# The subtraction of 22 more weight quarters moved from VectorE to GpSimd in a two-layer streaming encoder step

## The chip, the cores and the metric

The kernel runs on one core of a Trainium2 chip. The metric is device time in microseconds (us), as the median of the runs of one kernel. The profile is one more execution, recorded by the hardware profiler. Engine names follow the profile: PE is TensorE (PEld its weight loads), DVE is VectorE, ACT is ScalarE, POOL is GpSimd and SP is SyncE.

## The reference, cut to what matters

One inference step of a two-layer encoder: 512 prompt tokens and 8 streams of 16 new tokens, width 1024, all in float32. Layer 0 runs latent attention and differential attention side by side, layer 1 runs stick-breaking attention. Both layers start with a wide input projection and end with an output projection.

```
h = x @ w_in                                   # layer 0
a = softmax(q1 k1) - lam * softmax(q2 k2)      # differential heads, 4 of them, values 128 wide
o = [o_mla * silu(g_mla), rmsnorm(a @ v) * silu(g_diff)] @ w_out
x = layernorm(alpha * x + o)
q, k, v, g = split(x @ w_in)                   # layer 1, 16 heads of 64
later = reverse_cumsum(log_rem) - log_rem
o = ((exp(log_beta + later) @ v) * silu(g)) @ w_out
x = layernorm(alpha * x + o)
```

## The kernel before

**Two words for one weight.** A projection in float32 is done as three faster matmuls. Each float32 operand is split in a high word (the value rounded to the type fp32r) and a low word (the value minus its high word): high times high, high times low and low times high are summed in PSUM. For the weights, ACT makes the high word with a cast from the staging buffer (line 1414) and another engine makes the low word by a subtraction of two 128x512 tiles in SBUF (`w_lo = stage - w_hi`).

**Sections and quarters.** The weights come as 36 sections, listed by name in SECTIONS in the order of use: A, dv, dk, dq, G and gd (two each), four output sections of layer 0 (out000, out010, out001, out011), then k, v, g and q for each of four stick-breaking groups (k0 to q3), and four output sections of layer 1. A section has four quarters of 128x512, so a quarter has a number n from 0 to 143 (section times 4 plus quarter). Three staging buffers hold the quarters that arrive, and two section slots hold the words. SP loads quarter n + 3 when quarter n has been split.

**One schedule, five queues.** `make_schedule` writes out one list of jobs by hand. Every engine walks the same list, does its own part of each job, in order, and waits on semaphores for the parts of the others. The job `("cvt", n)` is the split of quarter n. The conversions of a section stand beside the jobs that project the section before it, so the fourth quarter is split just ahead of the section's first use. PE waits for each quarter of a section separately, at the first job that uses it (`wait_quarter`, which calls `wait_split`).

**Who subtracts.** DVE makes the low words (line 1641) of 136 quarters. POOL makes those of the 8 quarters of out100 and out110 (line 956), the set POOL_SPLITS. Two semaphores count them: `cvt_done` for DVE and `pool_cvt_done` for POOL.

**What else stands in POOL's queue.** POOL issues the loads of the key caches (line 894 in the differential steps, four descriptors each; line 903 in the stick-breaking steps, eight each), each after DVE has turned the keys before (lines 1747 and 1755). It issues the stores of k and v (lines 972 and 974), and it computes the power of -0.5 for the norms (lines 951 and 964).

**The two stages that the change touches.** In the differential steps (about 205 to 345 us) the sections G and gd are projected and out000 is begun between the attention steps; the attention part needs, from DVE, the row maxima (line 1760), the difference of two softmaxes (line 1787), the key transposes (line 1747) and the copies of turned probabilities (lines 1803 and 1805). In the stick-breaking groups (about 455 to 705 us for the sections k1 to g3), DVE does the scans (line 1771) and the steps around them (lines 1767 and 1773).

Of the kernel before, what the change touches and what calls it, by code (L numbers as in the profile page):

```python
# [55 lines left out]
GROUPS, GH = 4, 4  # L56
# [121 lines left out]
QUARTERS = 4  # L178
SECTIONS = [name + i for name in ("A", "dv", "dk", "dq", "G", "gd") for i in "01"]
# [2 lines left out]
    SECTIONS += [f"{_kind}{_g}" for _kind in ("kvgq" if _g + 1 < GROUPS else "kvqg")]  # L182
SECTIONS += ["out100", "out110", "out101", "out111"]
TWO_SUMS = ("A",)
POOL_SPLITS = range(QUARTERS * (len(SECTIONS) - 4), QUARTERS * (len(SECTIONS) - 2))


def convert(*sections):
# [239 lines left out]
def trunk_kernel(nc, a, out):  # L428
# [9 lines left out]
    def sem(name):  # L438
        return ctx.enter_context(nc.semaphore(name))
# [4 lines left out]
    with ctx:  # L444
# [123 lines left out]
        hi_done, cvt_done = sem("hi_done"), sem("cvt_done")  # L568
        pool_cvt_done = sem("pool_cvt_done")
# [67 lines left out]

        def wait_split(eng, n):

            if n in POOL_SPLITS:  # L640
                eng.wait_ge(pool_cvt_done, n - POOL_SPLITS.start + 1)
            else:
                eng.wait_ge(cvt_done, n + 1 - (len(POOL_SPLITS) if n >= POOL_SPLITS.stop else 0))

        def sums_of(t):

# [87 lines left out]
        def _(sp):  # L734
# [58 lines left out]
            for job in schedule:  # L793
                kind = job[0]
                if kind == "cvt" and 0 < job[1] < QUARTERS * len(SECTIONS) - STAGES:
                    wait_split(sp, job[1])
                    load_quarter(job[1] + STAGES)
# [75 lines left out]
        def _(pool):  # L873
# [33 lines left out]
            for job in schedule:  # L907
# [40 lines left out]
                elif kind == "post":  # L948
                    pool.wait_ge(pow_in, pow_no[job])
                    sums = sums_of(job[1])  # L950
                    nc.gpsimd.tensor_tensor(ss[:, 2, sums], ss[:, 1, sums], minus_half[:, 0:DH], ALU.pow).then_inc(pow_out, 1)
                elif kind == "cvt" and job[1] in POOL_SPLITS:
                    n = job[1]
# [35 lines left out]
        def _(pe):  # L989
# [25 lines left out]
            def wait_quarter(job, sec, quarter):  # L1015

                if units[sec][0] == job:
                    wait_split(pe, QUARTERS * SECTIONS.index(sec) + quarter)
# [583 lines left out]
        def _(dve):  # L1602
# [25 lines left out]
            for job in schedule:  # L1628
                kind = job[0]
                done = drained[where[job][0]] if job in where else None  # L1630
                if job in two_parts_no:
# [3 lines left out]
                    v.tensor_tensor(dst(xT_lo), src, dst(xT_hi).bitcast(F32), ALU.subtract).then_inc(done, 1)  # L1635
                elif kind == "cvt" and job[1] not in POOL_SPLITS:
                    n = job[1]
# [378 lines left out]
```

## Time and profile before

| what | value |
|---|---|
| median of 3 runs | 816.06 us (814.87 to 817.48) |
| the profiled execution, its own time | 814.89 us |
| span of the profiled execution | 813.1 us |
| mean granted TensorE clock | 0.996 of full speed |
| PE, DVE, ACT, POOL busy | 96%, 68%, 48%, 23% of the span |

The span runs from the first to the last instruction of the program; the execution's own time has 1.8 us more around it. A busy share is an average over stages with different limits. The ends of matmuls are modelled in the profile, so the time at which one starts is the firmer number.

### The profile page before, as it was taken

The page shows a single profiled execution, that of the slowest core. Times are in us where ns is not written, and L with a number is a line of the kernel's source. Part 1 is how long each engine was busy: PE and PEld are TensorE (multiplying, and loading weights), DVE is VectorE, ACT ScalarE, POOL GpSimd, SP SyncE. Part 2 cuts the span into 40 slices and gives each one's busy share as a digit, 9 for nine tenths or more (in the row PEclk, how much of TensorE's full clock was granted, in tenths as well). Part 3 has the DMA queues.
Part 4 walks back from the last instruction along what each step waited for, and adds up shares of the span by engine and source line. Part 5 has one row for each costly group of instructions (what it writes and reads, how often), then busy time and mean ns, then how long its engine had stood idle before and what let it go on. Part 6 is the DMA issues. An engine that isn't in the chain of part 4 may idle for free.

```text
span 813.1 us, 16632 instructions
## 1 busy us (share of the span) xinstructions
PE 780.2 (96%) x6396; PEld 683.0 (84%) x6396; DVE 552.7 (68%) x1087; ACT 392.5 (48%) x903; POOL 186.1 (23%) x262
## 2 busy tenths in 40 slices
PE   7999999999999998899999999999999999999996
PEld 6997798898879887678899998889898878877674
DVE  5566266666676668766942475777677777888878
ACT  4233534344534433432324656675566665687710
POOL 2120010000311231000240043223322333673002
PEclk9999999999999999999999999999999999999999
DMA  7732121211524344414133344334433444445213
GB/s 245 176 95 63 52 65 54 73 48 36 141 66 128 82 126 129 142 54 156 59 108 111 101 118 132 106 106 127 123 112 96 137 120 128 111 121 157 69 40 129
DMA packets 62284, 86.23 MB, mean 106 GB/s; under 512 B 7936, under 2 KB 47648, under 8 KB 62208
## 3 DMA queue, kind: packets, MB, share of 16 engines
q1 hardware_dynamic: 52832, 61.88, 24.9%
q0 software_dynamic: 9376, 23.29, 11.0%
q8 instruction: 53, 0.87, 0.4%
q14 instruction: 23, 0.19, 0.1%
HBM read 74.25 MB, written 10.90 MB: 105 GB/s over the span
## 4 chain that ended last, share of the span: by engine, by line
PE 74%; DVE 10%; issue 9%; ACT 4%; POOL 2%; DMA 0%; DVEq 0%; SPq 0%; ACTq 0%; POOLq 0%
PE turn L991 26%; PE pair L991 16%; PE value L991 13%; PE proj L991 11%; PE turn L1040 2%; DVE probs L1771 1%; POOL rstd L964 1%; DVE vm L1747 1%; PE turn L1214 1%; PE proj L1040 1%; PE value L1040 1%; PE proj L1214 1%; DVE probs L1773 1%; PE value L1214 1%; DVE xT_lo L1646 1%
## 5 line engine op out<-in xcount | busy, mean ns | idle before, releaser
L1641 DVE TENSOR_TENSOR w_words<-stage,w_words 128x512 fp32r<-128x512 f32 (+1 forms) x136 | 91.7, 681 | 81.5 <-ACT w_words L1414 81.2
L991 PE MATMUL turn<-w_words,xT_hi 128*128 128x256 f32 (+2 forms) x664 | 141.4, 309 | 1.0 <-DVE xT_lo L1646 0.7
L991 PEld LDWEIGHTS turn<-w_words,xT_hi 128*128 128x128 f32 x664 | 106.7, 190 | 6.2 <-DVE x_sb L1903 1.5
L991 PE MATMUL turn<-w_words,xT_lo 128*128 128x256 f32 (+2 forms) x340 | 101.9, 300 | 0.0
L903 POOL DMA_DIRECT2D k_c<-in_cache_sb_k_dram x128 | 82.5, 653 | 84.2 <-DVE k_cT L1755 78.2
L1414 ACT CAST w_words<-stage 128x512 fp32r<-128x512 f32 (+1 forms) x144 | 87.2, 616 | 28.9 <-DMA stage<-in_w_in_even_dram 14.5
L991 PE MATMUL turn<-xT_hi,w_words 128*128 128x320 f32 x384 | 90.0, 314 | 0.0
L991 PE MATMUL value<-w_words,xT_hi 128*128 128x256 f32 (+2 forms) x360 | 79.9, 316 | 2.6 <-DVE w_words L1641 2.1
L991 PE MATMUL proj<-w_words,xT_hi 128*128 128x256 f32 (+2 forms) x384 | 75.8, 296 | 0.6 <-DVE w_words L1641 0.5
L991 PE MATMUL pair<-w_words,xT_hi 128*128 128x512 f32 (+2 forms) x272 | 71.6, 349 | 0.1
L991 PEld LDWEIGHTS turn<-w_words,xT_lo 128*128 128x128 f32 x340 | 64.7, 190 | 2.5
L991 PEld LDWEIGHTS turn<-xT_hi,w_words 128*128 128x128 f32 x384 | 65.1, 188 | 0.5 <-DVE w_words L1641 0.2
L1483 ACT ACTIVATE work<-pair,peak 128x512 f32<-128x512 f32 (+4 forms) x80 | 40.9, 516 | 50.9 <-DVE peak L1760 50.6
L991 PEld LDWEIGHTS value<-w_words,xT_hi 128*128 128x128 f32 x360 | 59.3, 195 | 6.8 <-DVE xT_lo L1646 2.1
L1771 DVE TENSOR_TENSOR_SCAN probs<-probs 128x512 f32<-128x512 f32 (+4 forms) x80 | 62.3, 812 | 1.7
L991 PEld LDWEIGHTS proj<-w_words,xT_hi 128*128 128x128 f32 x384 | 60.6, 191 | 2.5 <-DVE w_words L1641 0.7
L991 PE MATMUL turn<-xT_lo,w_words 128*128 128x320 f32 x192 | 59.3, 309 | 0.0
L991 PE MATMUL value<-w_words,xT_lo 128*128 128x256 f32 (+2 forms) x192 | 57.4, 299 | 0.0
L991 PE MATMUL proj<-w_words,xT_lo 128*128 128x256 f32 (+2 forms) x196 | 56.3, 287 | 0.0
L894 POOL DMA_DIRECT2D mlaK<-in_cache_diff_k_dram x32 | 25.2, 794 | 133.9 <-DVE vm L1747 81.6
L991 PEld LDWEIGHTS pair<-w_words,xT_hi 128*128 128x128 f32 x272 | 47.2, 188 | 7.2 <-issue 0.8
L991 PE MATMUL pair<-w_words,xT_lo 128*128 128x256 f32 (+2 forms) x152 | 49.3, 325 | 0.0
(497 smaller groups left out, 1700.2 us busy)
## 6 DMA issues: line engine op xcount, KB each, us to landing
stage<-in_w_in_odd_dram SPq DMA_DIRECT2D x64, 256.0 KB, 2.7
stage<-in_w_in_even_dram SPq DMA_DIRECT2D x44, 256.0 KB, 2.8
k_c<-in_cache_sb_k_dram POOLq DMA_DIRECT2D x128, 64.0 KB, 2.4
v_c<-in_cache_sb_v_dram SPq DMA_DIRECT2D x32, 256.0 KB, 3.0
mlaK<-in_cache_diff_k_dram POOLq DMA_DIRECT2D x32, 128.0 KB, 3.4
mlaK<-in_cache_diff_v_dram SPq DMA_DIRECT2D x8, 512.0 KB, 4.9
stage<-in_w_out_even_dram SPq DMA_DIRECT2D x16, 256.0 KB, 2.6
stage<-in_w_out_odd_dram SPq DMA_DIRECT2D x16, 256.0 KB, 2.7
```

Source lines behind the costliest of these rows:

```text
L894: pool.dma_start(dk_c[rows, b % 2, :, :, :].rearrange("r m h c -> r (m h) c"), dk_cache[b][:, :, rows]).then_inc(dk_in[b % 2], 16)
L903: pool.dma_start(k_c[j * SQ:(j + 1) * SQ, blk, :, :].rearrange("r b (m c) -> r (b m) c", c=SQ), sk_cache[:, both, c0:c0 + SQ]).then_inc(kc ...
L964: nc.gpsimd.tensor_tensor(rstd[:, i, :], mv[:, i, 1:2], minus_half[:, 0:1], ALU.pow).then_inc(pow_out, 1)
L991: return nc.tensor.matmul(o, l, r, start=first, stop=last)
L1040: i = nc.tensor.transpose(ps(job)[0:c, c0:c0 + r], src, ident[0:r, 0:r])
L1214: m = nc.tensor.transpose(ps(job)[0:kn, j * P:(j + 1) * P], p[:, k0:k0 + kn], ident[:, :])
L1414: nc.scalar.copy(piece(w_hi[:, sec % 2, k * 512:(k + 1) * 512]), piece(stage[:, n % STAGES, :])).then_inc(hi_done, 1)
L1483: e = nc.scalar.activation(prob(s, i), ps(score)[:, i, 0:width(s)], ACT.Exp, bias=peak[:, r, i:i + 1], accum_out=total[:, r, i:i + 1])
L1641: v.tensor_tensor(piece(w_lo[:, sec % 2, words]), piece(stage[:, n % STAGES, :]), piece(w_hi[:, sec % 2, words].bitcast(F32)), ALU.subtrac ...
L1646: v.tensor_tensor(xT_lo[:, ks, cols], src[:, ks, cols], xT_hi[:, ks, cols].bitcast(F32), ALU.subtract).then_inc(ocvt_done, 1)
L1747: v.transpose(dk_cT[:, b % 2, heads, :].rearrange("p h (r m) -> p h m r", r=SQ), dk_c[:, b % 2, :, heads, :].rearrange("p m h c -> p h m c ...
L1771: i = v.tensor_tensor_scan(c, c, c, 0.0, ALU.add, ALU.max)
```

## The change

POOL_SPLITS becomes a list made from a table by section name. The 8 quarters of out100 and out110 stay with POOL. Added are quarters 1 and 3 of G1, gd0, gd1, out000 and out010 (ten), and quarter 3 of k, v, g and q of groups 1, 2 and 3 (twelve). The waits count how many quarters up to n are POOL's. The order of the schedule is not changed, and POOL does its new subtractions at their places in it.

```
-POOL_SPLITS = range(QUARTERS * (len(SECTIONS) - 4), QUARTERS * (len(SECTIONS) - 2))
+SPLIT_BY_POOL = {"out100": range(4), "out110": range(4)}
+SPLIT_BY_POOL |= {name: (1, 3) for name in ("G1", "gd0", "gd1", "out000", "out010")}
+SPLIT_BY_POOL |= {f"{kind}{g}": (3,) for g in range(1, GROUPS) for kind in "kvgq"}
+POOL_SPLITS = [QUARTERS * n + k for n, name in enumerate(SECTIONS) for k in SPLIT_BY_POOL.get(name, ())]
...
         def wait_split(eng, n):
 
+            by_pool = sum(m <= n for m in POOL_SPLITS)
             if n in POOL_SPLITS:
-                eng.wait_ge(pool_cvt_done, n - POOL_SPLITS.start + 1)
+                eng.wait_ge(pool_cvt_done, by_pool)
             else:
-                eng.wait_ge(cvt_done, n + 1 - (len(POOL_SPLITS) if n >= POOL_SPLITS.stop else 0))
+                eng.wait_ge(cvt_done, n + 1 - by_pool)
```

## Rows read from the trace of the kernel before

**Rows 1.** Windows over two stages: length, busy us per engine, clock, DMA share, GB/s.

```profile
205.00:345.00 140.00, 130.33 (x1189) 113.83 (x1187) 103.35 (x218) 60.50 (x192) 28.34 (x35) 0.99 0.43 117
455.00:705.00 250.00, 247.07 (x2327) 219.78 (x2326) 179.79 (x326) 156.19 (x299) 79.58 (x128) 1.00 0.41 118
```

**Rows 2.** By source line: subtraction on DVE (205:345), on POOL; key transposes; ns min/median/max.

```profile
L1641 DVE TENSOR_TENSOR w_words<-stage,w_words x23: 681/684/693, 206.5 to 344.5; 128x512 fp32r<-128x512 f32 x23
...
L956 POOL TENSOR_TENSOR w_words<-stage,w_words x8: 1264/1949/2295, 709.1 to 744.0; 128x512 fp32r<-128x512 f32 x8
...
L1755 DVE STREAM_TRANSPOSE k_cT<-k_c x32: 665/685/714, 465.7 to 743.4; 128x512 f32<-128x512 f32 x32
```

**Rows 3.** Timeline of DVE and POOL, 721 to 730: start us, duration us, instruction, idle before.

```profile
721.82 0.96 DVE L1646 TENSOR_TENSOR xT_lo<-oT,xT_hi 128x768 fp32r<-128x768 f32 x1 [3.18 <-ACT xT_hi L1418]
...
726.51 0.82 DVE L1964 TENSOR_TENSOR gT<-gT,probs 128x640 f32<-128x640 f32 x1
...
726.57 1.90 POOL L956 TENSOR_TENSOR w_words<-stage,w_words 128x512 fp32r<-128x512 f32 x1 [2.63 <-ACT w_words L1414]
...
727.24 2.04 DVE L1646 TENSOR_TENSOR xT_lo<-oT,xT_hi 128x768 fp32r<-128x768 f32 x1
```

**Rows 4.** Timeline around the split of quarter 3 of G1: ACT, DVE and PE.

```profile
247.30 0.61 ACT L1414 CAST w_words<-stage 128x512 fp32r<-128x512 f32 x1
...
248.05 0.49 DVE L1839 SCALAR_TENSOR_TENSOR o_mT<-o_mT,w_uk 128x320 f32<-128x320 f32 x1
248.46 0.68 DVE L1641 TENSOR_TENSOR w_words<-stage,w_words 128x512 fp32r<-128x512 f32 x1
...
252.86 0.65 PE L991 MATMUL proj<-mlaK,probs 128*32 128x128 f32 x16 [0.27 <-issue]
```

**Rows 5.** Timeline around quarter 3 of gd0: POOL, DVE and PE.

```profile
272.40 1.05 POOL L951 TENSOR_TENSOR ss<-ss,minus_half 128x4 f32<-128x4 f32 x1
...
274.93 0.62 DVE L1787 SCALAR_TENSOR_TENSOR work<-work,coef 128x384 f32<-128x384 f32 x1
...
274.62 0.50 PE L991 MATMUL proj<-w_words,xT_hi 128*128 128x256 f32 x2 [0.52 <-DVE w_words L1641]
```

**Rows 6.** Timeline around quarter 3 of gd1: DVE and PE.

```profile
297.41 0.69 DVE L1641 TENSOR_TENSOR w_words<-stage,w_words 128x512 fp32r<-128x512 f32 x1
...
299.50 0.40 PE L991 MATMUL turn<-w_words,xT_hi 128*128 128x256 f32 x2
...
301.52 0.64 PE L991 MATMUL turn<-mlaK,probs 128*32 128x128 f32 x16 [0.50 <-issue]
```

**Rows 7.** Timeline around quarter 1 of out000: POOL, ACT and PE.

```profile
313.06 3.17 POOL L894 DMA_DIRECT2D mlaK<-in_cache_diff_k_dram  x4 [8.45 <-DVE vm L1747]
...
320.07 0.38 ACT L1429 ACTIVATE kr_c<-value 128x256 f32<-128x256 f32 x1
...
325.10 0.66 PE L991 MATMUL pair<-vm,w_uq 128*32 128x256 f32 x8 [0.46 <-issue]
```

**Rows 8.** Timeline around quarter 3 of out000: ACT and PE.

```profile
330.40 0.63 ACT L1414 CAST w_words<-stage 128x512 fp32r<-128x512 f32 x1
...
331.99 0.70 PE L991 MATMUL value<-w_words,xT_hi 128*128 128x512 f32 x2 [1.73 <-DVE w_words L1641]
...
335.52 0.50 PE L991 MATMUL value<-w_words,xT_hi 128*128 128x512 f32 x1 [0.47 <-DVE x_sb L1898]
```

**Rows 9.** Stick-breaking timelines: quarter 3 of k1 (ACT, PE), of v3 (DVE, PE).

```profile
461.92 0.61 ACT L1414 CAST w_words<-stage 128x512 fp32r<-128x512 f32 x1
...
464.86 0.40 PE L991 MATMUL turn<-w_words,xT_hi 128*128 128x256 f32 x2
...
652.11 0.69 DVE L1641 TENSOR_TENSOR w_words<-stage,w_words 128x512 fp32r<-128x512 f32 x1 [0.28 <-ACT w_words L1414]
...
658.63 0.64 PE L991 MATMUL pair<-k_cT,qblk 128*32 128x256 f32 x8 [0.82 <-DVE probs L1773]
```

**Rows 10.** A window of the differential steps with a lower granted clock (columns of rows 1).

```profile
314.60:318.20 3.60, 3.60 (x20) 3.60 (x19) 2.79 (x5) 2.35 (x9) 1.63 (x3) 0.53 0.66 149
```

## Prediction

> **What bounds the kernel now.** I read the windows first. In the differential steps PE is busy for 130.3 of 140 us, in the stick-breaking stretch for 247.1 of 250 [rows 1]. So PE has 9.7 us of idle time in the first and 2.9 us in the second, and no relief of DVE can give back more than these 12.6 us. DVE is busy for 103 of 140 us and 180 of 250: it is far from full, and its work matters only where PE stands still for it. Next come the timelines, read at each place where a quarter changes hands: the reader is to see which PE idle time, in the brackets at the row's end, lies behind a DVE subtraction, and what else is queued there. Four such places stand in rows 4, 6, 8 and 9. The word "issue" in a bracket means that the profile shows no releaser; at 252.86 and 301.52 it is the copy of turned probabilities by DVE, whose queue I followed back instruction by instruction to the subtraction.
>
> **What is moved, and its price on either engine.** A subtraction takes 0.684 us on DVE [rows 2]. Instructions on DVE overlap by some 0.08 us (the product at 248.05 takes 0.49 us, and the next starts 0.41 us after it [rows 4]), so taking one away shortens DVE's queue by 0.60 us. 22 of them are 13.2 us of DVE time, most of it where DVE has slack. On POOL the same subtraction took 1.264 to 2.295 us [rows 2]. Why it varies shows in rows 3. The subtraction of line 1646, on 768 columns with both inputs in SBUF, took 0.96 us alone and 2.04 us while POOL subtracted. A product of the same kind (line 1964) began 0.06 us before POOL's subtraction; that product took its 0.82 us, and POOL's instruction took 1.90 us, 0.64 more than the shortest. No key transpose of line 1755 took over 0.71 us in the whole run, though some ran beside POOL's subtractions [rows 2]; those of line 1747 are the same operation. So the two engines take turns: a DVE instruction with two SBUF inputs waits for a whole POOL subtraction, or POOL waits for it, while transposes and work that reads PSUM go on.
>
> The Trainium skill (SBUF — State Buffer, "Who interferes with whom") says the same more sharply: VectorE with two SBUF inputs and a GpSimd instruction that reads SBUF share a port pair, whichever starts first holds it for its whole instruction, and the other blocks. The trace agrees, with the 2.04 us for 0.96. By the pure durations (0.60 us taken off DVE) every move would be a gain or nothing; by this rule a move can cost. The order of issue makes it a rival below.
>
> The price of one lost race on DVE is then 1.264 - 0.60 = 0.66 us more than before; a POOL subtraction that nobody needs soon costs nothing.
>
> **Place by place, as change of PE's time.**
>
> G1, quarter 3. The subtraction goes from 248.46, the key transposes behind it start 0.60 us earlier, and PE's idle 0.27 us before 252.86 goes [rows 4]: -0.3. The product of line 1839 at 248.05 must win the port; if POOL's instruction is first, the chain is 0.66 us longer. Bounds -0.3 and +0.66. The cast that releases POOL ends at 247.91, 0.14 us before that product, so the two come to the port almost together. I take the first, since the same order at 726.51 went to DVE with a lead of 0.06 us [rows 3].
>
> gd0, quarter 3. POOL first finishes a power at 272.40 + 1.05 = 273.45 [rows 5], and the product of line 1839 (0.49 us, as in rows 4) holds the port at that moment, so the low word is there at 273.95 + 1.26 = 275.2, where PE used it at 274.62: 0.6 late. The product of line 1787, until now at 274.93, waits to 275.2 as well, 0.3 late. I take +0.4 between the two; bounds by the shortest and the longest POOL time from 273.46, +0.1 (274.72) and +1.1 (275.75).
>
> gd1, quarter 3. The transposes follow at once and don't conflict. DVE's queue is 0.60 us shorter and PE's idle 0.50 us before 301.52 goes: -0.5. POOL is free then; from about 297.4 it ends at 298.7, at the latest 299.7, and PE's use is at 299.50 [rows 6]. Bounds -0.6 and -0.3.
>
> out000, quarter 1. POOL issues key descriptors until 313.06 + 3.17 = 316.23. Behind the removed subtraction DVE has three instructions with two SBUF inputs in a row (lines 1646, 1888 and 1787). The first waits for POOL: +0.66. What is queued behind is the row maximum, ACT's exponential and the gate's tanh at 320.07, then DVE's gate, another subtraction, the transposes and PE's score at 325.10, which already waits 0.46 us [rows 7]. I take +0.6. A gain is excluded, because the tanh at 320.07 also waits for PE's own product. Bounds 0 and +0.66.
>
> out000, quarter 3. The cast ends at 331.03; POOL ends at about 332.4, PE's use at 331.99 becomes 0.4 late. PE then has work up to 335.05 (335.52 less its idle 0.47) and gets to the next product at 335.45; the drain that it waited for there comes 0.60 us earlier [rows 8]. So -0.1. With 2.3 us on POOL it is 1.4 - 0.5 = +0.9. Bounds -0.1 and +0.9.
>
> out010, two quarters. Nothing on PE waits close behind them: 0. One lost race delays the drain that frees a bank: +0.66 as the bound.
>
> v3, quarter 3. From 652.11 DVE runs without a gap through copy, transposes and scans to the subtraction of line 1773 for which PE idles 0.82 us before 658.63 [rows 9]. POOL's turn falls on the transposes and on work that reads PSUM. So -0.6; bounds -0.6 and 0.
>
> The other fourteen (quarter 1 of G1, gd0 and gd1, eleven in the stick-breaking groups): 0. What covers them is PE's own queue, which has 2.9 us of idle time in 250 us. The closest is k1: its cast ends at 462.53, PE's use is at 464.86 [rows 9], 2.33 us for a POOL subtraction of 1.26 to 2.30. Were a cover gone, a scan that waits for the port would cost 0.66.
>
> SP loads quarter n + 3 when n is split, so 22 loads are issued up to 1.6 us later (2.30 - 0.68); in both stages no cast waits for them by a comparable margin: 0. POOL's stores and key loads come behind its subtractions, by up to 2.3 us; each key load is for a step after the next one: 0.
>
> Sum: -0.3 + 0.4 - 0.5 + 0.6 - 0.1 - 0.6 = -0.5 us. Lower bounds add up to -1.5, upper ones to +3.7 (0.66 + 1.1 - 0.3 + 0.66 + 0.9 + 0.66). The sum is made in the profiled execution (814.89 us, a span of 813.1 and 1.8 around it), 1.2 us under the median; I apply it to the median: 816.06 - 0.5 = 815.6 us. Within 0.3% (2.4 us) a measurement of this kernel can hardly tell a change.
>
> **Rivals.** *POOL takes the port first.* At G1 the cast ends only 0.14 us before DVE's product, and gd0 and out000 have like orders. If POOL gets there first and its subtractions take their long time, the terms are the upper bounds, with v3 at -0.6: +3.1 us, 819.2. For it speaks that POOL won against line 1646 in rows 3; against it, that DVE won with a lead of 0.06 us. It decides from about four lost races on PE's path (4 x 0.66 = 2.6). Chance 0.20. This is where the skill's rule on the order of issue would lead.
>
> *More is freed than the sum says.* From 314.6 to 318.2 the granted clock is 0.53, nearly all at the lower level (1.2 of 2.4 GHz), right after several pockets of PE idle time; it costs at most 3.6 x 0.47 = 1.7 us [rows 10]. If the shifted work makes no such pocket and all lower bounds hold: -1.5 - 1.7 = -3.2 us, 812.9. For it speaks that gd1's idle time just ahead goes; against, that the largest pocket lies behind a subtraction that isn't moved. Chance 0.18.
>
> *DVE isn't relieved at all*: it hands the 0.60 us back by waiting for the port, and PE's queue hides the rest: 816.1. It falls within 0.3%, as does the forecast; the two share 0.62, of which 0.45 is the forecast's. Its own range takes all lower bounds, or two lost races (2 x 0.66): 814.6 to 817.4.
>
> **Range and chances.** The two outer rivals end at 812.9 and 819.2; I leave a little of the upper one out: 812.9 to 818.8. Faster by over 0.3%: 0.18; within: 0.62; slower: 0.20.
>
> **What would show it.** Right: 22 POOL subtractions more, 1.3 to 2.3 us each, PE idle gone near 301.5 and 658.6, PE idle before gd0's quarter 3 about 1.1 us instead of 0.52, and lines 1646, 1787 and 1888 doubled where POOL subtracts. Wrong: PE idle in the differential steps that falls by more than 2 us (races won, or the low clock gone), or rises by more than 2 us with POOL as the releaser.

## The result and the profile after

The changed kernel takes 817.62 us (median of 20 runs, 816.88 to 820.58); the kernel before, run beside it, takes 816.32 us. The ratio is 1.002, with a 95% interval of 1.0013 to 1.0028, so it is 1.1 to 2.3 us slower. The forecast was 815.6 us. The profiled execution took 817.34 us, its span 815.3 us. Lines from the function `wait_split` on are 4 higher than before: 1645 is DVE's subtraction, 960 POOL's, 1843 the product that was 1839.

The windows of the changed kernel, with the columns of rows 1:

```profile
205.00:345.00 140.00, 129.03 (x1150) 113.36 (x1149) 104.10 (x206) 60.18 (x193) 39.87 (x44) 0.98 0.44 117
455.00:705.00 250.00, 247.89 (x2333) 220.70 (x2333) 178.21 (x311) 154.66 (x298) 94.00 (x138) 1.00 0.41 116
...
335.60:339.10 3.50, 3.50 (x34) 2.84 (x33) 2.42 (x8) 1.52 (x7) 0.94 (x1) 0.51 0.64 218
```

Against rows 1, PE's idle time grew from 9.7 to 11.0 us in the differential steps and fell from 2.9 to 2.1 us in the stick-breaking stretch. DVE issues 12 instructions fewer in the first window, and is yet busy 0.75 us longer. The last row is a second stretch at half clock (1.2 of 2.4 GHz), beside the one near 315 us that the kernel before also has [rows 10].

By source line, with min/median/max in ns: POOL's subtractions from 205 to 705 us, then the products of line 1843 in the whole run.

```profile
L960 POOL TENSOR_TENSOR w_words<-stage,w_words x22: 1263/1286/1314, 235.7 to 702.7; 128x512 fp32r<-128x512 f32 x22
...
L1843 DVE SCALAR_TENSOR_TENSOR o_mT<-o_mT,kr_c x4: 492/493/493, 227.0 to 266.6; 128x320 f32<-128x320 f32 x4
L1843 DVE SCALAR_TENSOR_TENSOR o_mT<-o_mT,w_uk x4: 1534/1550/1564, 235.8 to 274.3; 128x320 f32<-128x320 f32 x4
```

All 22 of POOL's subtractions took the short time: POOL waited for DVE nowhere. DVE did. Its four products that met one took 1.55 us instead of 0.49, and they were not alone: sixteen DVE instructions waited, by some 15 us together (four products by 1.06 each; by 1.58 at line 1858, 0.86 and 1.03 at 1789, 0.56 at 1968; five scans by 0.21 to 1.38; and three copies of line 1955 by 1.03). The relief was to be 13.2 us. DVE's whole busy time went from 552.7 to 554.7 us, about the difference of the two.

Timeline at quarter 3 of G1, for rows 4:

```profile
247.65 0.61 ACT L1418 CAST w_words<-stage 128x512 fp32r<-128x512 f32 x1
...
248.34 1.29 POOL L960 TENSOR_TENSOR w_words<-stage,w_words 128x512 fp32r<-128x512 f32 x1 [11.39 <-ACT w_words L1418]
...
248.41 1.56 DVE L1843 SCALAR_TENSOR_TENSOR o_mT<-o_mT,w_uk 128x320 f32<-128x320 f32 x1
249.89 2.16 DVE L1751 STREAM_TRANSPOSE vm<-mlaK 128x512 f32<-128x512 f32 x2
...
253.69 0.64 PE L995 MATMUL proj<-mlaK,probs 128*32 128x128 f32 x16 [0.75 <-issue]
```

POOL starts 0.08 us after the cast's end (247.65 + 0.61 = 248.26) and 0.07 us ahead of the product. The transposes behind it come late, and PE's idle 0.27 us has become 0.75.

Timelines at quarter 3 of gd0 and gd1, for rows 5 and 6, and at v3 (the PE row of rows 9):

```profile
274.23 1.27 POOL L960 TENSOR_TENSOR w_words<-stage,w_words 128x512 fp32r<-128x512 f32 x1
...
275.56 0.50 PE L995 MATMUL proj<-w_words,xT_hi 128*128 128x256 f32 x2 [0.61 <-POOL w_words L960]
...
302.20 0.64 PE L995 MATMUL turn<-mlaK,probs 128*32 128x128 f32 x16
...
660.69 0.64 PE L995 MATMUL pair<-k_cT,qblk 128*32 128x256 f32 x8
```

At gd0 PE now waits for POOL. At gd1 and v3 the brackets are gone: PE no longer idles (0.50 and 0.82 us before).

Timelines at quarters 1 and 3 of out000, for rows 7 and 8:

```profile
313.76 3.16 POOL L898 DMA_DIRECT2D mlaK<-in_cache_diff_k_dram  x4 [8.46 <-DVE vm L1751]
316.94 1.29 POOL L960 TENSOR_TENSOR w_words<-stage,w_words 128x512 fp32r<-128x512 f32 x1
...
316.53 2.27 DVE L1858 TENSOR_TENSOR lat<-lat,g_sub 128x512 f32<-128x512 f32 x1
...
326.71 0.66 PE L995 MATMUL pair<-vm,w_uq 128*32 128x256 f32 x8 [0.84 <-issue]
...
334.14 0.70 PE L995 MATMUL value<-w_words,xT_hi 128*128 128x512 f32 x2 [2.27 <-POOL w_words L960]
...
338.06 1.15 PE L995 MATMUL value<-w_words,xT_hi 128*128 128x512 f32 x2
```

Line 1858 took 2.27 us for 0.69, and the score behind that chain waits 0.84 instead of 0.46 us. At quarter 3 PE's wait grew from 1.73 to 2.27 us; the next product takes 1.15 us instead of 0.73, because it runs at half clock.

**Where the time went, by stage.** For every trace, the start of the same matmul was compared with the trace of before. The columns are what was gained (-) or lost (+) up to 200 us, from 200 to 345, from 455 to 705, and behind 705 us; then where a stretch at half clock began between 205 and 345 us. Before: 314.7.

| trace | to 200 | 200-345 | 455-705 | behind 705 | half clock from |
|---|---|---|---|---|---|
| changed kernel | +0.38 | +2.60 | -0.91 | +0.21 | 315.1 and 335.6 |
| e1 stick only | +2.07 | +0.78 | -0.95 | +0.29 | 335.3 |
| e2 differential only | +1.65 | +1.67 | +0.02 | 0.00 | 324.5 |
| e3 out000 q3 back | +1.07 | +1.85 | -0.94 | +0.25 | 323.6 |
| e4 two quarters | +3.07 | -0.68 | -0.95 | -0.01 | 316.6 |
| e5 behind DVE | +0.73 | -0.02 | -0.94 | +0.21 | 333.1 |
| e6 fill | +2.31 | -1.84 | -0.87 | +2.10 | 333.1 |
| e7 out000 q3 alone | +1.98 | +1.22 | +0.01 | +0.12 | 335.2 |
| e8 seven chosen | +1.86 | -2.92 | -1.73 | +0.07 | none |
| e9 pieces | +2.22 | +1.80 | -0.67 | +2.22 | 335.9 |
| e10 old eight | +1.25 | -0.01 | +0.01 | +1.68 | 315.5 |
| e11 nine and old eight | +1.58 | -3.24 | -1.72 | +1.59 | 331.4 |
| e12 nine | +3.05 | -4.06 | -1.74 | +2.76 | none |

The first column is no work of the change: up to 200 us all kernels do the same, and the profiled execution of before was the quickest there. Between 705 and 735 us five of these traces have a stretch at half clock too: e6 from 715.4 us, e9 from 718.2, e10 from 728.5, e11 from 723.9 and e12 from 712.9. It makes some 1.5 us of the last column of each, and no other trace has one there. So single traces are compared by stage, and whole times only as medians.

### The profile page after: what moved, and what is told of

It reads as the page before. It is cut to its first block, busy times and chain, and to the rows that moved or that the text cites. A ratio compares the mean times of both kernels' runs of the same rounds, so it can differ in the third digit from the quotient of the medians.

```text
span 815.3 us, 16632 instructions
## 1 busy us (share of the span) xinstructions
PE 781.6 (96%) x6396; PEld 684.5 (84%) x6396; DVE 554.7 (68%) x1065; ACT 392.3 (48%) x903; POOL 214.6 (26%) x284
## 4 chain that ended last, share of the span: by engine, by line
PE 75%; issue 9%; DVE 9%; ACT 4%; POOL 2%; DMA 0%; DVEq 0%; SPq 0%; ACTq 0%; POOLq 0%
PE turn L995 26%; PE pair L995 17%; PE value L995 13%; PE proj L995 12%; PE turn L1044 2%; POOL rstd L968 1%; PE turn L1218 1%; DVE probs L1775 1%; DVE vm L1751 1%; PE proj L1044 1%; PE value L1044 1%; PE proj L1218 1%; PE value L1218 1%; DVE probs L1777 1%; DVE xT_lo L1650 1%
## 5 line engine op out<-in xcount | busy, mean ns | idle before, releaser
L1645 DVE TENSOR_TENSOR w_words<-stage,w_words 128x512 fp32r<-128x512 f32 (+1 forms) x114 | 76.7, 681 | 76.4 <-ACT w_words L1418 76.3
L960 POOL TENSOR_TENSOR w_words<-stage,w_words 128x512 fp32r<-128x512 f32 x30 | 42.8, 1432 | 107.1 <-ACT w_words L1418 106.9
L1775 DVE TENSOR_TENSOR_SCAN probs<-probs 128x512 f32<-128x512 f32 (+4 forms) x80 | 66.2, 861 | 1.6
```

The costliest lines, as they stand in the source:

```text
L960: nc.gpsimd.tensor_tensor(w_lo[:, sec % 2, words], stage[:, n % STAGES, :], w_hi[:, sec % 2, words].bitcast(F32), ALU.subtract).then_inc(p ...
L1645: v.tensor_tensor(piece(w_lo[:, sec % 2, words]), piece(stage[:, n % STAGES, :]), piece(w_hi[:, sec % 2, words].bitcast(F32)), ALU.subtrac ...
L1775: i = v.tensor_tensor_scan(c, c, c, 0.0, ALU.add, ALU.max)
```

## Experiments

**e1 and e2: one half each.**

```
 e1: the line with (1, 3) for G1, gd0, gd1, out000, out010 left out
 e2: the line with (3,) for k, v, g, q of groups 1 to 3 left out
```

> Only the twelve quarters of k1 to g3 are POOL's; the ten differential ones are back on DVE. Theory (the loss sits at single places of the differential steps): the scans that meet a subtraction still wait (2.1 us instead of 0.72 near 484 and 568 us), but PE's queue hides them; PE's idle before the score near 658 us goes as in the changed kernel, 0.9 us earlier there, nothing else moves by over 0.2: 815.4 us, ratio 0.9989 (0.998 to 0.9995). Rival (every wait of DVE for the port costs PE a little, wherever it is): the stick-breaking half gives no gain, ratio 1.000 to 1.001.

> Only the ten quarters of the differential steps are POOL's. Theory: the whole loss is here, without the 0.9 us that v3's quarter 3 gave back: +2.6 us, 818.9, ratio 1.003 (1.002 to 1.004), and a second stretch at half clock near 335 us. Rival (the loss is spread over both halves): +0.7 to +1.3 us, ratio 1.001 to 1.0016.

e1: 816.19 us, ratio 0.9995 (0.9986 to 1.0004). e2: 817.99 us, 1.0016 (1.0007 to 1.0025). By the traces the gain of the one half is 0.95 us at v3, and the loss lies in the other half alone: where only the ten are moved, the stick-breaking stretch is unchanged (+0.02). e2's time came out at the rival's figure, because the theory's 2.6 us had taken over a stretch at half clock from one execution. The two scans did take 2.1 us, at no cost to PE. e1 also shows what nobody had expected, in its windows (columns of rows 1):

```profile
314.60:318.20 3.60, 2.57 (x32) 2.46 (x33) 2.22 (x7) 2.25 (x8) 2.98 (x4) 1.00 0.46 134
335.30:338.80 3.50, 3.50 (x36) 2.71 (x34) 3.34 (x9) 0.60 (x3) 0.01 (x1) 0.51 0.67 204
```

Nothing is moved there in e1, and yet the half clock has left 315 us and stands at 335, where it costs 0.78 us. At 315 us it cost nothing: at full clock PE is busy for only 2.57 of the 3.60 us, so the slower matmuls of before fill time in which it stands idle in e1; counted from 200 us, e1 is 0.01 us behind before at 327 us.

**e3 and e7: quarter 3 of out000, undone and alone.**

```
 e3: +SPLIT_BY_POOL["out000"] = (1,)
 e7: SPLIT_BY_POOL = out100, out110 and {"out000": (3,)}
```

> The changed kernel with quarter 3 of out000 back on DVE; 21 quarters stay with POOL. Theory (the late low word at 332 us lengthens PE's idle time from 1.73 to 2.27 us, and the half clock from 335.6 us follows from that): no second stretch at half clock, 0.5 us less of waiting and 0.8 us less of slow clock, 1.3 us less than the changed kernel, 816.3, ratio to the kernel before 1.000 (0.999 to 1.001). Rival (the clock falls there from the idle times before, at 313 to 327 us, which the other quarters have lengthened): the half clock comes again, only 0.5 us are gained, ratio 1.001 to 1.0015.

> Only quarter 3 of out000 is POOL's. Theory (the low word is 0.5 us late, and the drain behind it comes 0.7 us earlier): the output product near 332 us starts 0.5 us later, the next one at 335.5 us 0.2 us earlier; ratio 1.000 (0.9993 to 1.0007) with one stretch at half clock between 310 and 340 us. Rival (the longer idle time of PE, 2.3 us instead of 1.7, brings a stretch at half clock from about 335 us in most executions): +0.8 to +1.4 us, ratio 1.001 to 1.0017, and a lower mean clock than before in most of the runs.

e3: 816.77 us, ratio 1.0002 (0.9993 to 1.0011). e7: 817.63 us, 1.0009 (0.9998 to 1.002). So this quarter is a loss within the change, of 0.0018 as a difference of two ratios; alone it is 0.0009, and that interval still holds 1. That its longer idle time brings the half clock isn't shown: e1 has it at 335 us without the move, and ten of e7's twelve runs had the mean clock of 0.996 that 17 of the 31 runs of before beside it have. It isn't excluded either: nine of those 31 runs had 0.998, and none of e7's. In e2 (half clock elsewhere) PE was 0.5 us late at the product and 0.2 early at the next, as the theory had it; in e7 (half clock at 335.2, as in e1) the stage lost 1.22 against e1's 0.78, so the late word cost 0.44 and was not won back. Which of the two an execution gets, the move doesn't decide.

**e4: the two winners alone.**

```
 SPLIT_BY_POOL = out100, out110 and {"gd1": (3,), "v3": (3,)}
```

> Only quarter 3 of gd1 and quarter 3 of v3 are POOL's, the two where PE's idle time went. Theory: -0.63 and -0.89 us, which add up: 814.8, ratio 0.998 (0.9975 to 0.999). Rival (a gain near 302 us is lost again at the next wait of PE that another engine ends, near 312 us): only 0.9 us of the 1.5 are left, ratio 0.999.

815.67 us, ratio 0.9987 (0.9978 to 0.9996). The ratio lies between the two figures and tells neither apart; by stage both gains are whole, -0.68 and -0.95 us, and nothing is lost again near 312 us. At these two places, where PE idled behind the subtraction and nothing races it on POOL, the move is a gain.

**e5: five races taken away.**

```
...
+   if SECTIONS[sec] == "G1" or SECTIONS[sec] == "gd0" and n % QUARTERS == 1:
+       pool.wait_ge(silu_done, len(products))            # line 1843 of the step
+   elif SECTIONS[sec] in behind and n % QUARTERS == 1:   # out000, out010
+       pool.wait_ge(weigh_done, weigh_no[behind[SECTIONS[sec]]])
```

> The changed kernel, but five of POOL's subtractions also wait until DVE has finished the instruction that had to wait for them: the product of line 1843 (G1 quarters 1 and 3, gd0 quarter 1), the weighing of lines 1789 and 1791 (quarter 1 of out000 and of out010). Theory (lost races are what turned the gain into a loss): line 1843 takes 0.49 us again instead of 1.55, line 1858 0.69 instead of 2.27, line 1789 0.22 instead of 1.08; PE's start of the value product of DS 0 is 0.3 us earlier than in the kernel before instead of 0.5 later, and the 0.5 to 0.9 us near 321 and the 0.5 near 343 us go: about 1.7 us less than the changed kernel, 815.9, ratio 0.9995 (0.9985 to 1.0005). Rival (PE waits because the low words come late, not because DVE does): the subtractions now come later still, ratio 1.002 or more.

815.39 us, ratio 0.9989 (0.9979 to 0.9999). The same 22 quarters, and 0.0031 less than the changed kernel: 2.5 us. Timelines of DVE, POOL and PE:

```profile
248.75 0.49 DVE L1849 SCALAR_TENSOR_TENSOR o_mT<-o_mT,w_uk 128x320 f32<-128x320 f32 x1
249.16 2.22 DVE L1757 STREAM_TRANSPOSE vm<-mlaK 128x512 f32<-128x512 f32 x2
...
249.38 1.31 POOL L966 TENSOR_TENSOR w_words<-stage,w_words 128x512 fp32r<-128x512 f32 x1 [11.35 <-DVE o_mT L1849]
...
315.87 0.69 DVE L1864 TENSOR_TENSOR lat<-lat,g_sub 128x512 f32<-128x512 f32 x1
...
318.77 1.26 POOL L966 TENSOR_TENSOR w_words<-stage,w_words 128x512 fp32r<-128x512 f32 x1 [2.50 <-DVE work L1797]
```

The product takes 0.49 us again, the transposes follow at once, and POOL subtracts beside them. PE gains 0.44 us at G1 where it lost 0.47, and 0.65 from 312 to 327 us where it lost 0.91. Not every race is gone: the product at quarter 3 of gd0 still takes 1.55 us, and behind the moved first quarters of G1 and gd0 two other DVE instructions now wait, by 1.13 and 1.05 us, at 0.1 us of PE at most.

**e6: an instruction that reads nothing.**

```
# for the 22 quarters; operands shortened
-   nc.gpsimd.tensor_tensor(w_lo, stage, w_hi, ALU.subtract)
+   nc.gpsimd.memset(w_lo, 0.0)
```

> The changed kernel, but for the 22 quarters POOL fills the low word with zeros instead of subtracting: an instruction of the same place, output and count that reads nothing from SBUF. The low words of these quarters are left out of the products. Theory (POOL holds DVE off because its subtraction reads SBUF): DVE's products and scans beside it keep their usual times (0.49, 0.69 and 0.72 us), no PE time is lost at 253, 321 and 343 us; like the run with the waits and no late word at 278 and 334 us: 814.8, ratio 0.998 (0.997 to 0.999). Rival (any POOL instruction on SBUF holds DVE off, whatever it reads): the DVE instructions wait for the fill as they did for the subtraction, ratio 1.000 to 1.002.

815.27 us, ratio 0.9982 (0.9972 to 0.9992), as the theory had it. Timelines of POOL and DVE:

```profile
250.25 0.53 POOL L964 MEMSET w_words<- 128x512 f32 x1 [12.14 <-ACT w_words L1421]
...
250.34 0.49 DVE L1846 SCALAR_TENSOR_TENSOR o_mT<-o_mT,w_uk 128x320 f32<-128x320 f32 x1
...
543.01 0.52 POOL L964 MEMSET w_words<- 128x512 f32 x1 [7.11 <-ACT w_words L1421]
...
543.14 0.84 DVE L1958 COPY qblk<-qT 64x256 f32<-64x256 f32 x2
```

POOL is again 0.09 us ahead, but the product keeps its 0.49 us. So it is the reading of SBUF that held it off, not POOL's place in time. The whole time of e6 says less, since the fill takes 0.53 us instead of 1.29 and no low word is late. The copies of line 1958, with one SBUF input, did wait: in three groups the first took 0.54 us, where 0.28 is usual. Both are what the Trainium skill (SBUF — State Buffer, "Who interferes with whom") states: a GpSimd instruction that only writes doesn't contend with a two-input one, and a copy can run in a mode that takes the shared ports.

**e9: four small instructions for one.**

```
# for the 22 quarters; operands shortened
+   for i in range(4):   # 128 columns each
+       ins = nc.gpsimd.tensor_tensor(w_lo[cols], stage[cols], w_hi[cols], ALU.subtract)
+   ins.then_inc(pool_cvt_done, 1)
```

> The changed kernel, but each of the 22 subtractions is made on POOL by four instructions of 128 columns instead of one of 512. Theory (the port goes from one engine to the other at the end of an instruction): a DVE product that comes 0.07 us after POOL waits for one piece, at most 0.5 us, so line 1843 takes 0.6 to 1.0 us instead of 1.55 and line 1858 about 1.1 instead of 2.27; POOL's four pieces take 1.5 to 2.5 us together. About 1 us less than the changed kernel: 816.6, ratio 1.0004 (0.999 to 1.0015). Rival (POOL keeps the port as long as its next instruction stands ready): DVE waits for all four pieces, line 1843 takes 1.55 us or more and the ratio is 1.002 or more.

820.34 us, ratio 1.0037 (1.0025 to 1.0049): the worst of all. Timelines of POOL and DVE:

```profile
250.18 1.97 POOL L963 TENSOR_TENSOR w_words<-stage,w_words 128x128 fp32r<-128x128 f32 x4 [10.24 <-ACT w_words L1422]
...
250.25 0.73 DVE L1847 SCALAR_TENSOR_TENSOR o_mT<-o_mT,w_uk 128x320 f32<-128x320 f32 x1
...
317.87 0.97 DVE L1862 TENSOR_TENSOR lat<-lat,g_sub 128x512 f32<-128x512 f32 x1
318.76 0.95 DVE L1654 TENSOR_TENSOR xT_lo<-o_mT,xT_hi 128x512 fp32r<-128x512 f32 x1
...
318.29 3.01 POOL L963 TENSOR_TENSOR w_words<-stage,w_words 128x128 fp32r<-128x128 f32 x4
...
485.53 2.50 DVE L1779 TENSOR_TENSOR_SCAN probs<-probs 128x272 f32<-128x272 f32 x1
...
485.73 1.72 POOL L963 TENSOR_TENSOR w_words<-stage,w_words 128x128 fp32r<-128x128 f32 x4
```

At the products the port passes at the end of a piece: they wait 0.24 us instead of 1.06, as the theory said. Not everywhere: the two scans that begin 0.2 us ahead of POOL's record (near 485.5 and 569.5 us) waited through all four pieces, as the rival had it, and took 2.50 us where one instruction had made them 2.10. The theory's time was wrong. The four pieces take 1.7 us where DVE takes no turn between them, 1.97 with the product and 3.01 with three instructions, for one instruction's 1.29; so PE waited 1.1 us more at gd0's quarter 3 and 1.0 at out000's, for low words.

**e8, e10, e11 and e12: a version made from this.**

```
 e8:  {"G1": (3,), "gd0": (2,), "gd1": (0, 3), "out000": (0,), "v3": (3,), "g3": (1,)}
      G1 and gd0 wait for silu_done (line 1843), out000 for post_done (the gate)
 e10: out100 and out110 alone; quarter 0 of out100 waits for the scans in work,
      quarter 0 of out110 for the low words of line 1650
 e11: e8 with "out000": (0, 1, 2), each behind its DVE step, and the waits of e10
 e12: e11 without the waits of e10
```

> Seven quarters are POOL's, each just ahead of DVE's key transposes, for which PE waits next: G1 3, gd0 2, gd1 0 and 3, out000 0, v3 3 and g3 1; those with a DVE product just before them wait until it is done (line 1843 for G1 and gd0, the gate of line 1892 for out000). Theory (a subtraction costs nothing on POOL beside transposes and shortens DVE's queue by 0.6 us): PE's idle time of 0.3 to 0.6 us each before 253, 270, 287, 302 us goes, 0.6 near 313, 0.9 near 659 and 0.8 near 695: -3.8 us, 812.9, ratio 0.9953 (0.994 to 0.9975). Rival (gains before 313 us are handed back at the next wait, which another engine ends): only those near 302, 659 and 695 us stay, -2.3 us, ratio 0.997.

> The kernel before (the eight quarters of out100 and out110 alone are POOL's), with two waits more: quarter 0 of out100 until DVE has finished the scans of the step then in work (line 1777), quarter 0 of out110 until DVE has made the low words of line 1650. Theory (there too DVE waits for POOL's port, on the path of PE): the scans of 1.46 and 2.25 us near 709 us take 1.2 each, PE's idle time of 1.4 us before the score near 714 us falls to 0.2, line 1650 takes 0.96 instead of 2.04 us near 727 and the 0.8 us before 735 us go: -1.3 to -2 us, ratio 0.998 (0.9975 to 0.9985). Rival (the weights of the output projection are then late, or PE waits for another engine at those places): ratio 0.9995 to 1.001.

> The seven chosen quarters, two more of out000 (quarter 1 once DVE has weighed the step behind it, quarter 2 once it has made the low words of line 1650), and the two waits for the old eight. Theory (the gains add up): 0.6 us for quarter 1 and up to 0.5 for quarter 2 before 326 us, 1.3 to 2 us from the old eight, on top of the 0.33% of the seven: -5.5 us, 810.9, ratio 0.9935 (0.992 to 0.995). Rival (between 313 and 326 us PE is held by the chain through ACT and DVE that no subtraction lies on, and the old eight give nothing): ratio 0.9965.

> The nine quarters of the run before (G1 3, gd0 2, gd1 0 and 3, out000 0 to 2, v3 3, g3 1) with their waits, and the old eight as they were, without waits. Theory (what the old eight gain near 714 us is handed back near 727 us, so the nine alone make the time): -4.7 us, 812.1, ratio 0.9942 (0.993 to 0.9955). Rival (the two waits of the old eight gain in most executions what the profile of one did not show): ratio 0.996 or more, well above the 0.9928 with them.

| run | median, us | ratio | interval |
|---|---|---|---|
| e8 | 814.20 | 0.9967 | 0.9955 to 0.998 |
| e10 | 816.96 | 1.0002 | 0.9993 to 1.0011 |
| e11 | 811.49 | 0.9928 | 0.9914 to 0.9941 |
| e12 | 813.93 | 0.9963 | 0.995 to 0.9976 |

The seven chosen quarters gain at each place named, as their windows show (for rows 1):

```profile
205.00:345.00 140.00, 131.10 (x1208) 114.65 (x1208) 101.88 (x218) 62.66 (x201) 34.83 (x40) 1.00 0.45 119
455.00:705.00 250.00, 248.67 (x2362) 220.97 (x2360) 179.47 (x329) 157.41 (x303) 84.78 (x135) 1.00 0.42 120
```

PE is 0.8 and 1.6 us busier than in rows 1. By place: 0.45, 0.56, 0.58, 0.62 and 0.54 us at 253, 270, 287, 302 and 313 us, 0.89 and 0.86 at 659 and 695. No DVE instruction of the two stages waits in e8. Of these 4.5 us the ratio shows 2.7, near the 2.3 of the rival, though by place nothing is handed back before 345 us; where the rest went isn't known. In e12 the trace gains 5.8 us up to 705 and loses 2.8 behind it, 1.2 at the score (at 713.8 us in before) and 1.5 in the half clock from 712.9 us. In e10 the scans near 710 us take 1.2 us each, as expected, and PE is 1.26 us earlier at the score; 1.1 of it is handed back near 727 us, and alone the waits give nothing: the rival's figure, not the theory's. In e11, on top of the nine quarters, they give 0.0035, as a difference of two ratios from different chips; e12 itself came out at its rival's figure, not at the theory's, that the nine alone make the time. e11 is the fastest kernel of the study. The two scans that the wait of out100 protects, in before, e12 and e11:

```profile
708.82 3.63 DVE L1771 TENSOR_TENSOR_SCAN probs<-probs 128x512 f32<-128x512 f32 x2
...
706.10 4.88 DVE L1784 TENSOR_TENSOR_SCAN probs<-probs 128x512 f32<-128x512 f32 x2
...
705.42 2.34 DVE L1788 TENSOR_TENSOR_SCAN probs<-probs 128x512 f32<-128x512 f32 x2
```

So in e12's profiled execution the old eight cost more than in before, and the wait had more to win: PE's wait for the score is 2.43 us in e12 and 1.19 in before. Whether most executions of e12 lose there isn't known, and so why the waits help there and not alone stays open.

## Why the prediction was wrong, step by step

**The step that failed** is at G1: "The product of line 1839 must win the port ... I take the first". It counted from the cast's end to the product, 0.14 us, and took the order of the rows at 726.51 for the same, where DVE led by 0.06 us. But POOL starts 0.08 us after a cast (726.49 to 726.57 there too), so at G1 it was ahead by 0.06 us. The row decided the other way: +0.47 instead of -0.3. The price of that lost race was 1.06 - 0.60 = 0.46 us, less than the 0.66 of the prediction. The same order stood at G1's and gd0's first quarters, where PE's queue hid it. e5 turned the sign back by the order of issue alone and e6 by taking the read away, so this cause is shown. Of the rival "POOL takes the port first" the first half is what happened; the second, that POOL's subtractions take their long time, did not (1.26 to 1.31 us), and its 819.2 us were too high.

**A second step failed by more** at out000's quarter 3: "the drain that it waited for there comes 0.60 us earlier", which made -0.1 of a low word 0.4 late. In the profiled execution PE lost 1.4 us there, 0.6 to the late word and 0.8 to a half clock that the sum had at nothing; undoing this quarter alone (e3) gave back 0.0018, 1.5 us. What brings the half clock to this place stays open.

| term, us | forecast | changed kernel |
|---|---|---|
| G1 q3 | -0.3 | +0.47 |
| gd0 q3 | +0.4 | +0.44 |
| gd1 q3 | -0.5 | -0.63 |
| out000 q1 | +0.6 | +0.91 (312 to 327 us) |
| out000 q3 | -0.1 | +0.6, and 0.8 for the half clock |
| out010 | 0 | 0; +0.5 in e2 and e3 |
| v3 q3 | -0.6 | -0.89 |

- gd0: right in size by luck. The prediction let the product go first and POOL wait for it. POOL went first (274.23, the product 274.30), so the low word cost PE 0.1 us, and 0.35 came from the product behind POOL, which held up DVE's queue.
- gd1: right in mechanism and size, and e4 shows it by itself. At v3 the chain was right, the size 0.3 too small: PE's whole delay at the score went, not only what stood in the bracket.
- out000 q1: that the race is lost was right; it was line 1858 that waited, not 1646, and for 1.58 us, which is 0.98 net of the 0.60 taken off, not 0.66.
- out000 q3: the late word was foreseen (0.4; it was 0.54). The earlier drain came true where the clock is full (e2, 0.2 us early at the next product). In the profiled execution PE ran at half clock there and had no idle time left for an earlier drain to shorten.
- out010: "Nothing on PE waits close behind them" was wrong. A DVE instruction of one column (line 1789, 1.08 us instead of 0.22) delayed a drain, and PE lost 0.50 us in e2 and e3; in the changed kernel's trace the half clock hides it.
- The half clock stood in the forecast only as something to be gained. It was no gain at 315 us, and a second stretch cost 0.8 at 335 us.
- "DVE isn't relieved at all" is true of its total (552.7 to 554.7 us), but not harmless: the relief and the waits fall at different places, and PE meets both.
- Seen as foretold: 22 subtractions more on POOL (of 1.26 to 1.31 us), the idle time gone near 301.5 and 658.6. PE's wait before gd0's quarter 3 is 0.61 us where 1.1 was forecast. Not seen: lines 1646, 1787 and 1888 doubled; the instructions that waited were others (1843, 1858, 1789, the scans).

The terms sum to +1.7 us with the half clock, +0.9 without; the medians differ by 1.3. How often an execution of the changed kernel meets the second half clock isn't settled: its 20 runs have a mean clock of 0.9945, the 33 of before beside e1 have 0.9962.

## What to carry to other kernels

Before work is moved to GpSimd, list what VectorE issues within its duration, and count the race from the event that releases GpSimd plus the 0.08 us until it starts; an instruction with two SBUF inputs that came second waited to the end in nearly every case here. Move only what has PSUM work or transposes beside it, and make GpSimd wait for the VectorE instruction that would lose: that turned 1.002 into 0.9989 with the same 22 quarters. Where low words are needed soon, leave them: cutting the instruction in pieces shortened VectorE's wait at the products and made the low words late (e9, 1.0037).

## What the runs showed of the hardware that was not expected

- DVE waited even where it began first by the records: line 1858 at 316.53, POOL at 316.94, and two scans 0.2 us ahead of POOL. In these cases the cast that releases POOL had ended at least 0.12 us before DVE began (at 316.41 for line 1858), while POOL was still writing descriptors. That the race is decided there, and not at POOL's recorded start, fits these rows, but was not tried.
- In one case DVE's wait even ended before POOL's subtraction began by the records, in the changed kernel and in e2, e3 and e5 alike. In the changed kernel the cast ended at 288.12 us and POOL wrote descriptors up to 290.15; line 1789 took 1.25 us, 0.22 in before and in e6, and the next instruction with two SBUF inputs kept its 0.49:

```profile
288.52 1.25 DVE L1789 SCALAR_TENSOR_TENSOR coef<-total,lam,coef 128x1 f32<-128x1 f32 x1
289.81 0.49 DVE L1791 SCALAR_TENSOR_TENSOR work<-work,coef 128x256 f32<-128x256 f32 x1
...
290.16 1.31 POOL L960 TENSOR_TENSOR w_words<-stage,w_words 128x512 fp32r<-128x512 f32 x1
```

So behind descriptors the recorded span of a POOL subtraction is not always the time in which it holds DVE off. When it does stays open.

- A two-input instruction on 128x1 elements waits like a large one (1.08 us for 0.22).
- The half clock begins at 315 to 317, 324, 331 to 336 us or nowhere in the differential steps, in traces whose work there is nearly the same, and costs between 0 and 0.8 us by where PE has idle time to lose.
